# A mixture-of-experts layer: the loops of ScalarE and VectorE turned by two weight pairs, the sigmoid read-out first

## The edit

In both engines' programs, the loop body now begins at pair 2 and ends with pairs 0 and 1 of the next pass. Ahead of the loop, pairs 0 and 1 of the first pass are split before the read-outs of item 0. The sigmoid read-out comes before the split of the turned tokens, on DVE the gate product too. Behind the loop the last item's first two down pairs are those split by the loop's last pass.

```diff
--- before.py
+++ after.py
@@ -366,6 +366,7 @@
 
             return (P * b, P) if b >= 0 else (0, META)
 
+        AHEAD = 2
         EARLY_UPPER = ((0,), (1, 2), (3,), ())
         EARLY_LOWER = ((), (0,), (1,), (2, 3))
         masks_before = [sum(1 for h, b in att_items[:i] if b >= 0) for i in range(NI + 1)]
@@ -886,12 +887,15 @@
 
                 act.activation(dst[:, 0, :, :].rearrange("p (a b) c -> p a (b c)", b=4), turn_banks, ACT.Copy).then_inc(done, 1)
 
-            def read_gate_and_up(n, used):
+            def read_gate(n, used):
 
                 act.wait_ge(pair_used, used)
                 if not isinstance(n, int):
                     act.wait_ge(hid_ready, n)
                 act.activation(sig_t, gate_banks, ACT.Sigmoid, scale=ALPHA).then_inc(sig_done, 1)
+
+            def read_up():
+
                 act.activation(lin_t, up_banks, ACT.Copy, bias=1.0).then_inc(up_read, 1)
 
             def outputs_out(it):
@@ -906,12 +910,14 @@
                 upper(None, g)
             act.wait_ge(table_ready, 2)
             trip = act.value_load(trips[0:1, 0:1], min_val=E - 1, max_val=E - 1 + EXTRA)
+            for g in range(AHEAD):
+                upper(0, g)
+            read_gate(0, through(None, GU_PAIRS - 1))
             act.wait_ge(xs_turned, 2)
-            act.wait_ge(pair_used, through(None, GU_PAIRS - 1))
             upper_turned(xsT, xsT_hi)
-            read_gate_and_up(0, through(None, GU_PAIRS - 1))
+            read_up()
             with act.Fori(0, trip) as it:
-                for g in range(PAIRS):
+                for g in range(AHEAD, PAIRS):
                     upper(it, g)
                     if g == 3:
                         outputs_out(it)
@@ -919,13 +925,16 @@
                         act.wait_ge(hid_turned, it + 1)
                         act.wait_ge(pair_used, it * PAIRS + PAIRS)
                         upper_turned(hidT, hidT_hi)
+                read_gate(it + 1, through(it, GU_PAIRS - 1))
                 act.wait_ge(xs_turned, it + 3)
-                act.wait_ge(pair_used, through(it, GU_PAIRS - 1))
                 upper_turned(xsT, xsT_hi)
-                read_gate_and_up(it + 1, through(it, GU_PAIRS - 1))
-            for g in range(GU_PAIRS, PAIRS):
-                upper(trip, g, GU_PAIRS)
-                if g == GU_PAIRS:
+                read_up()
+                for g in range(AHEAD):
+                    upper(it + 1, g)
+            for g in range(GU_PAIRS + AHEAD - 1, PAIRS):
+                if g >= GU_PAIRS + AHEAD:
+                    upper(trip, g, GU_PAIRS)
+                if g == GU_PAIRS + AHEAD - 1:
                     act.wait_ge(hid_turned, trip + 1)
                     act.wait_ge(pair_used, trip * PAIRS + PAIRS)
                     upper_turned(hidT, hidT_hi)
@@ -1287,10 +1296,13 @@
                 upper_part, lower_part = (dst[:, i, :, :].rearrange("p (a b) c -> p a (b c)", b=4) for i in range(2))
                 v.tensor_tensor(lower_part, turn_banks, upper_part.bitcast(F32), ALU.subtract).then_inc(done, 1)
 
-            def glu(n):
+            def gate_product(n):
 
                 v.wait_ge(sig_done, n + 1)
                 v.scalar_tensor_tensor(out=sig_t, in0=sig_t, scalar=SIG_TOP, in1=gate_banks, op0=ALU.min, op1=ALU.mult).then_inc(gate_read, 1)
+
+            def glu(n):
+
                 v.wait_ge(up_read, n + 1)
                 v.tensor_scalar(lin_t, lin_t, LIMIT + 1.0, 1.0 - LIMIT, ALU.min, ALU.max).then_inc(up_cut, 1)
                 v.wait_ge(gate_read, n + 1)
@@ -1316,11 +1328,14 @@
                     v.tensor_copy(gates_T, banks[6][0:E, :].rearrange("p (a b) -> p a b", b=P)).then_inc(dense_ready, 1)
             prepare(2)
             v.wait_ge(table_ready, 2)
+            for g in range(AHEAD):
+                lower(0, g)
+            gate_product(0)
             lower_turned(xsT, xsT_hi, 1, xsT_lo)
             glu(0)
             trip = v.value_load(trips[0:1, 0:1], min_val=E - 1, max_val=E - 1 + EXTRA)
             with v.Fori(0, trip) as it:
-                for g in range(PAIRS):
+                for g in range(AHEAD, PAIRS):
                     lower(it, g)
                     if g == 4:
                         v.wait_ge(y_out, it * 16 + 16)
@@ -1334,15 +1349,17 @@
                         match_slots(it + 3)
                     if g == 8:
                         lower_turned(hidT, hidT_hi, it, hidT_lo)
+                gate_product(it + 1)
                 lower_turned(xsT, xsT_hi, it + 2, xsT_lo)
                 glu(it + 1)
-
-            lower(trip, GU_PAIRS, GU_PAIRS)
+                for g in range(AHEAD):
+                    lower(it + 1, g)
+
             lower_turned(hidT, hidT_hi, trip, hidT_lo)
             v.wait_ge(y_out, trip * 16 + 16)
             v.wait_ge(idx_step, trip * 3 + 3)
             v.tensor_copy(row_idx[:, :], row_tab[:, bass.ds(trip, 1)]).then_inc(row_moved, 1)
-            for g in range(GU_PAIRS + 1, PAIRS):
+            for g in range(GU_PAIRS + AHEAD, PAIRS):
                 lower(trip, g, GU_PAIRS)
             v.wait_ge(y_out, trip * 16 + 32)
             v.tensor_copy(row_idx[:, :], row_tab[:, bass.ds(trip + 1, 1)]).then_inc(row_moved, 1)
```

## The computation

```python
def clamped_swiglu(gu):
    gate, lin = jnp.split(gu, 2, axis=-1)
    gate = jnp.minimum(gate, SWIGLU_LIMIT)
    lin = jnp.clip(lin, -SWIGLU_LIMIT, SWIGLU_LIMIT)
    return (lin + 1.0) * (gate * jax.nn.sigmoid(SWIGLU_ALPHA * gate))

def expert_block(args):
    xb, e = args
    hid = clamped_swiglu(xb @ w_gu[e] + b_gu[e])
    return hid @ w_down[e] + b_down[e]
```

## The kernel as it stood

| what | value |
|---|---|
| median of 3 runs | 1579.72 us (1578.07 to 1580.04) |
| profiled execution: its time | 1579.89 us |
| profiled execution: span | 1577.7 us |
| TensorE (PE) matmuls busy | 1487.8 us, 94% of the span |
| VectorE (DVE) busy | 1247.4 us, 79% |
| ScalarE (ACT) busy | 999.8 us, 63% |
| granted TensorE clock, mean of the span | 0.969 |
| chain that ended last, share on PE | 79% |

### Profiler output for the unedited kernel

How to read it: one execution, slowest core, us unless ns; L and a number is a source line. 1 busy time by engine, 2 the same in 40 slices (tenths; PEclk the granted TensorE clock), 3 DMA queues, 4 the chain that set the end, 5 groups by cost and what they waited for, 6 DMA issues and landing times.

```text
span 1577.7 us, 20751 instructions
## 1 busy us (share of the span) xinstructions
PE 1487.8 (94%) x6895; PEld 1016.9 (64%) x6895; DVE 1247.4 (79%) x1161; ACT 999.8 (63%) x806; POOL 231.0 (15%) x236
## 2 busy tenths in 40 slices
PE   6999999996899999999999999999999999999992
PEld 5875554454576666666767666666766766666660
DVE  4233553336799999999999999999999999999967
ACT  4234443232677777777777777777777777777751
POOL 2002222001111111112111111112211111111200
PEclk8999999996899999999999999999999999999995
DMA  6201002507699999999999999999999999999917
GB/s 228 105 3 54 1 1 107 193 39 276 254 372 362 366 360 376 364 365 358 365 384 367 365 360 368 366 359 365 363 367 373 368 362 366 368 360 369 370 52 287
DMA packets 91176, 453.18 MB, mean 287 GB/s; under 512 B 11328, under 2 KB 11360, under 8 KB 57360
## 3 DMA queue, kind: packets, MB, share of 16 engines
q1 hardware_dynamic: 83648, 436.07, 73.5%
q0 software_dynamic: 7504, 16.79, 3.2%
HBM read 444.83 MB, written 17.56 MB: 293 GB/s over the span
## 4 chain that ended last, share of the span: by engine, by line
PE 79%; DVE 3%; DMA 1%; ACT 1%; issue 0%; POOL 0%; DVEq 0%; POOLq 0%; ACTq 0%
PE bank L660 69%; PE bank L623 3%; PE bank L654 3%; DVE res L1361 1%; PE bank L675 1%; PE bank L527 1%; PE bank L612 0%; DMA ring<-choice_rows 0%; PE bank L648 0%; DMA misc<-ffn_rows,tok_idx 0%; PE bank L553 0%; DVE ring L1368 0%; PE bank L602 0%; DMA choice_rows<-misc,row_idx 0%; PE bank L572 0%
## 5 line engine op out<-in xcount | busy, mean ns | idle before, releaser
L660 PE MATMUL bank<-parts 128*96 128x512 f32 x3072 | 995.0, 398 | 5.2 <-DVE low L1137 3.1
L1137 DVE TENSOR_TENSOR low<-ring,parts 128x2048 fp32r<-128x2048 f32 x384 | 870.9, 2288 | 71.3 <-ACT parts L859 68.8
L859 ACT ACTIVATE parts<-ring 128x2048 fp32r<-128x2048 f32 x384 | 738.1, 1924 | 277.8 <-PE bank L660 277.7
L660 PEld LDWEIGHTS bank<-parts 128*96 128x96 f32 x3072 | 498.7, 162 | 227.1 <-issue 14.8
L660 PE MATMUL bank<-low,parts 128*96 128x512 f32 x1536 | 608.6, 396 | 0.0
L660 PEld LDWEIGHTS bank<-low,parts 128*96 128x96 f32 x1536 | 249.5, 162 | 100.5
L1463 POOL DMA_INDIRECT misc<-ffn_rows,tok_idx x32 | 80.2, 2505 | 952.9 <-DVE tok_idx L1230 952.9
L516 PE MATMUL bank<-parts 128*128 128x512 f32 (+4 forms) x888 | 153.1, 332 | 5.7 <-DVE parts L985 3.0
L516 PEld LDWEIGHTS bank<-parts 128*128 128x128 f32 (+1 forms) x888 | 130.2, 192 | 32.3 <-DVE parts L985 9.1
L985 DVE TENSOR_TENSOR parts<-ring,parts 128x512 fp32r<-128x512 f32 x40 | 29.5, 737 | 70.8 <-ACT parts L763 70.8
L887 ACT ACTIVATE parts<-bank 128x768 fp32r<-128x768 f32 x65 | 51.7, 795 | 29.6 <-PE bank L654 29.6
(11 more groups left out here) (196 smaller groups left out, 776.2 us busy)
## 6 DMA issues: line engine op xcount, KB each, us to landing
ring<-in_w_gu_dram SPq DMA_DIRECT2D x256, 1024.0 KB, 6.8
ring<-in_w_down_dram SPq DMA_DIRECT2D x128, 1024.0 KB, 6.7
ring<-in_w_in_dram SPq DMA_DIRECT2D x6, 2048.0 KB, 8.9
ring<-choice_rows SPq DMA_DIRECT2D x8, 1024.0 KB, 12.0
ring<-in_w_out_dram SPq DMA_DIRECT2D x1, 4096.0 KB, 12.9
res<-in_x_dram SPq DMA_DIRECT2D x4, 512.0 KB, 5.3
ffn_rows<-ring SPq DMA_DIRECT2D x4, 512.0 KB, 2.8
out_dram<-ring SPq DMA_DIRECT2D x4, 512.0 KB, 2.7
```

Of the source, the lines that this page charges most:

```text
L660: mm = pe.matmul(out_bank[0:SLOTS, :], lhs[:, x_half, k, :], w[:, q * 512:(q + 1) * 512], start=(start and n == 0), stop=(stop and n == 2))
L859: act.activation(stage[:, g % STAGES, :, :], src, ACT.Copy).then_inc(hi_done, step_of(it, g))
L1137: v.tensor_tensor(dst, src, stage[:, g % STAGES, :, :].bitcast(F32), ALU.subtract).then_inc(lo_done, step_of(it, g))
```

## Expected

The prediction took TensorE to bound the expert loop and counted gains only at the loop's start: 3.7 us on the chain, with the clock together about 4.1 us, giving 1575.6 us, range 1573.7 to 1577.4.

## Measured

The kernel now needs 0.5% less time.

The kernel after takes 1570.36 us in the median of 5 runs (1569.58 to 1572.85), beside 1579.3 us for the kernel before (1577.9 to 1580.04, 5 runs): ratio 0.995, interval 0.9935 to 0.9964. It is faster, by 8.9 us between the medians, where 4.1 us were forecast. The profiled execution took 1570.36 us, its span is 1568.5 us, 9.2 us less than the span before.

What follows compares the result with a forecast made beforehand.

Steps and rivals of the forecast that it cites:

- The loop is bound by TensorE and neither gains nor loses: Expert loop, 450 to 1560 us: TensorE waits once, 2.1 us, so earlier ACT and DVE win no time.
- strongest way to a slower kernel: Loop's new boundary on ACT and DVE costs 31 or more passes 0.1 to 0.2 us, ending at 1582; slower: 0.04.
- The pairs ahead take the second wait away: Loop start: with pairs 0 and 1 split ahead, TensorE's 3.06 us wait for the first lower half goes.
- The table load stays on the chain: Loop start: table load 1.28 and sigmoid 1.07 run to 404.5 us, after pair 7 is used at 402.1 to 402.8.
- an aside worth 1.3 us: Loop start: if the sigmoid table is loaded before the wait for the last pair, another 1.3 us goes.
- the sum's 3.7 us: Loop start: pair matmuls follow at 407.8 us instead of 411.49, 3.7 us won, all on the chain.
- The clock gives back up to 0.6 us: Loop start: without the second pause, TensorE's half-speed work may end up to 0.6 us sooner.
- the two terms: Loop start: 3.7 us won on the chain and the earlier end of half-speed work, together about 4.1 us.

## Review

### Why the prediction had the place right and the size wrong

**The main cause.** The kernel is faster because TensorE pauses less where the expert loop begins. From the end of item 0's last gate and up pair (pair 7) to the end of the loop's first pair, the two traces of the kernel before show 14.35 and 14.41 us, the three of the kernel after 8.72, 8.64 and 8.68 us: 5.7 us. Two things make the difference. Splitting pairs 0 and 1 ahead, in time in which ACT and DVE were idle, takes away a wait of 3.06 us for the first lower half; with that alone, the read-outs in their old order, the stretch is 11.16 us. The sigmoid's read-out in front puts its table load of 1.28 us into ACT's idle time; with the new order alone, no pair split ahead, the stretch is 11.81 us. With the pairs split ahead, the old order and one small sigmoid of 128 x 1 behind the split of pair 1, it is 8.78 us, so what the order adds to the pairs is the table load's place.

**The loop is bound by TensorE and neither gains nor loses: right.** The prediction gave the loop that now begins at pair 2 no effect, since TensorE waited nowhere in it. From the first pair's end to the last transposes there are 1105.10 us before and 1105.13 us after. Its strongest way to a slower kernel, a cost of 0.1 to 0.2 us in each pass at the loops' new boundary, did not appear.

**The pairs ahead take the second wait away: right.** The prediction had the first pair's matmuls follow the biases at once. They do, in all five traces with the pairs ahead; the wait of 3.06 us is gone.

**The table load stays on the chain: wrong.** The prediction summed "table load 1.28 and sigmoid 1.07" behind the end of pair 7, and kept an early load only as an aside worth 1.3 us. In the kernel after the load runs at 395.59 us, 3.5 us before pair 7 ends: the load was executed ahead of the read-out's wait, straight behind the split of pair 1. In the old order it stood behind the split of the turned tokens, which itself waits for TensorE. The pair matmuls begin 4.8 us behind pair 7 instead of the forecast 5.7 and the 9.4 of before. So the sum's 3.7 us measured 4.5 (9.38 less 4.84 in the two chains). That is 0.8 us more and not 1.28, mainly because between the end of the turned tokens' lower half and the biases the three traces of the kernel after have 0.50, 0.34 and 0.34 us, where the forecast had 0.1. The Trainium skill, in "ScalarE: Activation LUTs", section "What ACT_TABLE_LOAD costs", gives about 1283 ns for a load and 1380 ns more of drain. The load agrees with 1.28 us here; the drain does not show: with the pairs alone the sigmoid began 1.31 us behind the end of the split ahead of it, and the measurement decides.

**The clock gives back up to 0.6 us: mis-sized.** The forecast counted 0.4 us of it in its 4.1. The first pair's 12 matmuls took 4.97 us before (5.03 in the second trace) and 3.88 us after (3.96 and 4.00): 1.1 us. TensorE had stood 4.49 and 3.06 us before, with 1.17 us of biases between, and stands 3.02 us once now. In the kernel before half speed was still granted 1.5 to 3.5 us behind the second pause:

```profile
413.00:415.00 2.00, 2.00 (x6) 1.27 (x5) 2.00 (x2) 1.98 (x2) 0.00 (x0) 0.50 0.00 0
```

Ten of the 12 matmuls ran at half speed there (about 0.43 us from one start to the next), and only five in the kernel after, where the biases ran in front of them without a pause between; the others took about 0.23 us. Together the two terms are 5.6 us, not 4.1. The forecast with both as measured would have been 1574.1 us, inside its range; what took the result of 1570.36 us out of it is not in this stretch.

**The rest of the 8.9 us.** The two profiled spans differ by 9.2 us. 3.0 us of that lie ahead of item 0, in unchanged code. That stretch took 371.0, 372.7 and 376.9 us in three traces of the kernel after, 373.9 and 375.7 in two of the kernel before, so the traces show no part of it as the change's, and what makes it vary is open. 1.6 us lie in the last item's down product, for which the prediction counted nothing: the pause of 2.11 us ahead of it is the same, but its 48 matmuls took 12.97 us before and 11.40 after. The granted clock in the 6 us behind the pause, first of the kernel before and then of the kernel after:

```profile
1524.00:1530.00 6.00, 5.67 (x18) 3.87 (x19) 4.31 (x4) 5.47 (x4) 0.93 (x1) 0.72 0.19 57
```

```profile
1515.50:1521.50 6.00, 5.77 (x25) 4.08 (x26) 4.30 (x4) 3.57 (x2) 0.93 (x1) 1.00 0.19 57
```

This is so in three traces of three of the kernel after, and in none of the five of other kernels, which give TensorE the same instructions there. Why the clock stays up in the kernel after is open. Chance is not excluded by eight traces.

Against that, about 1.0 us is lost at the very end in all five traces of kernels with the pairs split ahead, which the prediction put at nothing. DVE's last instruction ended 3.1 us before the span's end in the three traces of kernels without it and 4.1 us in the five with it. The last store of the output, 512 KB, takes longer to land. The DMA rows from DVE's last instruction to the span's end, first of the kernel before (1574.5 to 1577.7 us), then of the kernel after (1564.3 to 1568.5 us) (the last number of the store's row is the time from issue to landing, in us):

```profile
out_dram<-ring SPq DMA_DIRECT2D x1, 512.0 KB, 2.6
```

```profile
q14 instruction: 1, 0.01, 0.5%
out_dram<-ring SPq DMA_DIRECT2D x1, 512.0 KB, 3.6
```

It is 2.6 us in all three and 3.6 us in all five. In the five, one packet of a queue that loads instructions (q14) falls in that stretch; in the three there is none. This packet is the likely cause, but that is argued: no run moved it alone. With the order alone the stretch to the end is 0.4 us longer than before for another reason: one DMA that reads the experts' outputs back (`ring<-choice_rows`) took 5.42 us against 4.96 and 4.92.

**The range was too narrow.** It ran from 1573.7 to 1577.4 us, from three runs that lay within 2 us. Beside the experiments the same kernel before took 1574.63 to 1580.91 us in 35 runs, and the kernel after 1568.69 to 1578.55 in 12. Three comparisons of the kernel after gave ratios of 0.995, 0.9974 and 0.9964, and differences between the medians of 8.9, 5.1 and 6.6 us. The stretches that repeat add up to 6.3 us: 5.7 at the loop's begin and 1.6 in the last down product, less 1.0 at the end. The forecast gain of 4.1 us is what the smallest ratio difference gives and lies below all three differences of the medians. That the first comparison was the largest is chance. The medians of the two later sets, 1573.11 and 1572.84 us, lie below the range too, by 0.6 and 0.9 us.

### What to carry to other kernels

Where the engine that binds a loop waits for nothing inside it, look at its two ends: helpers stand idle there (ACT 10.45 us here) and the first pass's preparation can be done in that time. The passes themselves took 1104.9 to 1105.2 us in all eight traces. Look also at where a ScalarE table load stands in program order: behind an instruction that waits for the bound engine it is on the chain, behind one that does not wait it is free, and one small activation of the same function moves it (11.16 us to 8.78 us here). Before a gain of 0.3% is counted in microseconds, take more runs of the kernel before than three, and compare the stretch itself in two traces of each. Look at the end of the program as well: here the last store took 3.6 instead of 2.6 us wherever pairs were split ahead, though its own code had not changed.

### What the runs showed of the hardware

The table load of ScalarE did not wait for the semaphore of the activation behind it: it ran at 395.59 us, and the sigmoid stood 2.26 us more until TensorE was done.

TensorE's clock differs between executions of one program. Between 20 and 40 us, in code that the change does not touch, the granted clock was 0.75 and 0.70 in the two traces of the kernel before and 1.00, 0.86 and 1.00 in the three of the kernel after. The Trainium skill says in "TensorE: Matmul & The Clock Gate", section "What's actually happening", that the gate's watch does not start with the kernel, so that the same kernel shows different numbers of slow matmuls; the 0.86 beside 1.00 for one program agrees. The length of the stretch ahead of item 0 does not follow from this clock alone: with 1.00 it took 372.7 us in one trace and 376.9 us in another. Behind the same pause of 2.11 us ahead of the last down product the clock fell to half (1.2 GHz) for a time in five traces and stayed at full speed (2.4 GHz) in three.

One DMA of 512 KB at the end of the program took 2.6 us from issue to landing in three traces and 3.6 us in five; in the five, a packet of the instruction queue fell in the same stretch.
